# The order of split-precision products in one output tile: triples per k, or all high-part products ahead of the low-part ones

**Profiler page.** The page is one execution under the profiler, slowest core; times in us unless marked ns, Lnnn a source line. Parts: engine busy times, 40 slices in busy tenths (PEclk is TensorE's granted clock), DMA queues, the critical chain, the costliest instruction groups (busy, mean ns, idle before and its releaser), DMA issues.

```text
span 1597.1 us, 28605 instructions
## 1 busy us (share of the span) xinstructions
PE 1532.4 (96%) x11845; PEld 1416.6 (89%) x11845; DVE 1124.1 (70%) x1545; ACT 762.6 (48%) x899; POOL 11.5 (1%) x25
## 2 busy tenths in 40 slices
PE   6999999999999999999999999999999999999897
PEld 3999778899998887899998999988999999998886
DVE  5877884777778876655557556676556666788896
ACT  2422364555333441566344445544434433667785
POOL 0000000000000000000001000000000000000000
PEclk9999999999999999999999999999998999999999
DMA  9454333367777530245567444322433545678993
GB/s 362 164 208 149 142 126 112 127 241 257 289 271 243 188 136 27 106 165 197 203 227 255 159 172 162 142 106 106 153 120 132 188 182 212 259 298 323 361 364 135
DMA packets 43525, 310.28 MB, mean 194 GB/s; under 512 B 5239, under 2 KB 5624, under 8 KB 7000
## 3 DMA queue, kind: packets, MB, share of 16 engines
q1 hardware_dynamic: 41760, 301.75, 51.1%
q0 software_dynamic: 1264, 5.82, 1.1%
q10 hardware_dynamic: 392, 1.12, 0.2%
HBM read 307.63 MB, written 1.05 MB: 193 GB/s over the span
## 4 chain that ended last, share of the span: by engine, by line
PE 75%; DVE 10%; ACT 6%; DMA 4%; issue 3%; ACTq 0%; SPq 0%; POOL 0%; DVEq 0%
PE ps L693 16%; PE ps L695 15%; PE ps L694 15%; ACT whi L1641 3%; DMA raw<-weights_in 2%; DVE wlo L2164 2%; DVE macc L2183 2%; PE ps L937 2%; PE ps L758 1%; PE ps L759 1%; PE ps L763 1%; DMA mstart<-mod_start_in 1%; PE ps L780 1%; PE ps L781 1%; PE ps L782 1%
## 5 line engine op out<-in xcount | busy, mean ns | idle before, releaser
L2164 DVE TENSOR_TENSOR wlo<-raw,whi 128x2048 fp32r<-128x2048 f32 x170 | 388.1, 2289 | 206.6 <-ACT whi L1641 205.3
L1641 ACT ACTIVATE whi<-raw 128x2048 fp32r<-128x2048 f32 x201 | 383.5, 1912 | 191.2 <-PE ps L695 122.7
L693 PE MATMUL ps<-uhi,whi 128*128 128x256 f32 x1496 | 423.6, 283 | 4.1 <-DVE wlo L2166 3.3
L695 PE MATMUL ps<-ulo,whi 128*128 128x256 f32 x1496 | 415.3, 278 | 0.0
L694 PE MATMUL ps<-uhi,wlo 128*128 128x256 f32 x1496 | 415.3, 278 | 0.0
L693 PEld LDWEIGHTS ps<-uhi,whi 128*128 128x128 f32 x1496 | 280.8, 188 | 11.6 <-issue 6.3
L694 PEld LDWEIGHTS ps<-uhi,wlo 128*128 128x128 f32 x1496 | 281.1, 188 | 1.4 <-issue 1.2
L695 PEld LDWEIGHTS ps<-ulo,whi 128*128 128x128 f32 x1496 | 281.1, 188 | 0.1
L693 PE MATMUL ps<-hid_hi,whi 128*128 128x256 f32 x512 | 144.7, 283 | 2.3 <-ACTq L1830 1.6
L2183 DVE SCALAR_TENSOR_TENSOR macc<-raw,csil,macc 128x256 f32<-128x256 f32 x280 | 135.8, 485 | 9.8
L695 PE MATMUL ps<-hid_lo,whi 128*128 128x256 f32 x512 | 142.2, 278 | 0.0
(11 more groups left out here) (557 smaller groups left out, 3010.3 us busy)
## 6 DMA issues: line engine op xcount, KB each, us to landing
raw<-weights_in SPq DMA_DIRECT2D x247, 1024.0 KB, 4.8
y<-weights_in SPq DMA_DIRECT2D x15, 1024.0 KB, 6.3
spare<-weights_in SPq DMA_DIRECT2D x14, 1024.0 KB, 6.3
mstart<-mod_start_in SPq DMA_DIRECT2D x4, 2048.0 KB, 19.2
w1c<-cmp_w_in POOLq DMA_DIRECT2D x1, 2048.0 KB, 13.1
h<-x_in SPq DMA_DIRECT2D x1, 1024.0 KB, 8.2
ctx<-ctx_in SPq DMA_DIRECT2D x1, 1024.0 KB, 29.8
y<-decay_in ACTq DMA_DIRECT2D x1, 1024.0 KB, 4.7
```

The costliest lines, as they stand in the source:

```text
L693: mm(o, w0, x0, start=first, stop=False, **kw)
L695: return mm(o, w0, x1, start=False, stop=last, **kw)
L1641: fn(hi_at(i) if n is None else whi[:, sl, :], raw_at(i) if n is None else raw[:, sl, :], ACT.Copy).then_inc(s("hi_ready"), 1)
L2164: tt(lo_at(i), raw_at(i), f32(hi_at(i)), ALU.subtract).then_inc(s("lo_ready"), 1)
```

**Timings so far.**

| | us | |
|---|---|---|
| time, median of 3 runs | 1600.84 | 1598.51 to 1601.58 |
| the profiled execution | 1598.94 | its span 1597.1 |
| TensorE busy (matmuls) | 1532.4 | 96%, 11845 matmuls |
| TensorE weight loads | 1416.6 | 89%, 11845, beside the matmuls |
| VectorE busy | 1124.1 | 70% |
| ScalarE busy | 762.6 | 48% |
| mean granted TensorE clock | | 0.992 |

**Reference program.**

```python
def squared_relu_mlp(u, w_in, w_out):
    return jnp.square(jax.nn.relu(u @ w_in)) @ w_out
# second block
proj = h @ w_in
...
branch = jnp.einsum("nbsc,ncd->bsnd", ys, w_branch)
merged = jnp.sum(gates * branch, axis=2)
return merged @ w_out
...
hid = silu(einsum("td,edf->etf", t, w_gate)) * einsum("td,edf->etf", t, w_up)
out = einsum("etf,efd->td", hid * combine, w_down)
```

**Patch.**

`mm` is one matmul; `three` is the three of one k. The two other places, the branch by heads and the experts' down projection, are changed in the same way; in the branch by heads the wait for the high part of a head now stands ahead of the high-part products, and that for the low part ahead of the low-part ones. In `tiles` the waits for a part of the input are split likewise. `tiles_hi_first` is left as it was.

```diff
                 for m in range(width):
                     for x_i, (x0, x1) in enumerate(xs):
                         o = bank_of(m, x_i)
+                        wk = lambda w, k: w[:, sl, k * span + m * P:k * span + m * P + P]
+                        tag = x_wait[x_i] if x_wait else None
                         for k in range(kts):
-                            if callable(x_wait):
-                                if m == 0:
-                                    x_wait(k)
-                            elif x_wait and m == 0:
-                                tag = x_wait[x_i] if len(xs) > 1 else x_wait
-                                for c, part in cuts(tag, "lo"):
-                                    if part.start == k:
-                                        pe.wait_ge(*nth(tag, "lo", c + 1))
-                            w = k * span + m * P
-                            ins = three(o, whi[:, sl, w:w + P], wlo[:, sl, w:w + P], x0[:, k0 + k, :], x1[:, k0 + k, :],
-                                        first and k == 0, last and k == kts - 1)
+                            if tag and m == 0:
+                                by_parts("hi", tag, k)
+                            mm(o, wk(whi, k), x0[:, k0 + k, :], start=first and k == 0, stop=False)
+                            mm(o, wk(wlo, k), x0[:, k0 + k, :], start=False, stop=False)
+                        for k in range(kts):
+                            if tag and m == 0:
+                                by_parts("lo", tag, k)
+                            ins = mm(o, wk(whi, k), x1[:, k0 + k, :], start=False, stop=last and k == kts - 1)
...
                         for k in ks:
                             if m == 0:
+                                pe.wait_ge(s("nsa_out_hi"), k + 1)
+                            mm(o, wk(whi, k), yhi[:, MT * n + k, :], start=False, stop=False)
+                            mm(o, wk(wlo, k), yhi[:, MT * n + k, :], start=False, stop=False)
+                        for k in ks:
+                            if m == 0:
                                 pe.wait_ge(s("nsa_out_lo"), k + 1)
-                            ins = three(o, whi[:, sl, w:w + P], ..., yhi[:, MT * n + k, :], ylo[:, MT * n + k, :], False, k == 3 and m % 2 == 1)
+                            ins = mm(o, wk(whi, k), ylo[:, MT * n + k, :], start=False, stop=k == 3 and m % 2 == 1)
...
-                    for k in (2 * half, 2 * half + 1):
-                        ins = three(o, whi[:, sl, w:w + P], wlo[:, sl, w:w + P], ehi[:, k, :], elo[:, k, :], ...)
+                    for k in ks:
+                        mm(o, wk(whi, k), ehi[:, k, :], start=bool(j) and k == 0, stop=False)
+                        mm(o, wk(wlo, k), ehi[:, k, :], start=False, stop=False)
+                    for k in ks:
+                        ins = mm(o, wk(whi, k), elo[:, k, :], start=False, stop=k == 3 and (m % 2 == 1 or j > 0))
```

More of the change, by code:

```diff
@@ L1265, in branch_by_head @@
                             open_bank(ps[:, bank, :], whi[:, sl, 0:P])
+                        wk = lambda w, k: w[:, sl, k * 512 + m * P:k * 512 + m * P + P]
+                        for k in ks:
[3 more added lines that the diff above has]
+                            mm(o, wk(wlo, k), yhi[:, MT * n + k, :], start=False, stop=False)
                         for k in ks:
@@ L1268, in branch_by_head @@
                                 pe.wait_ge(s("nsa_out_lo"), k + 1)
-                            w = k * 512 + m * P
-                            ins = three(o, whi[:, sl, w:w + P], wlo[:, sl, w:w + P], yhi[:, MT * n + k, :], ylo[:, MT * n + k, :], False, k == 3 and m % 2 == 1)
+                            ins = mm(o, wk(whi, k), ylo[:, MT * n + k, :], start=False, stop=k == 3 and m % 2 == 1)
                         if ks[0] and m == 1:
@@ L1340, in dense_down @@
                     o = ps[:, 4 + 2 * j + m // 2, (m % 2) * T:(m % 2 + 1) * T]
-                    for k in (2 * half, 2 * half + 1):
-                        w = k * 512 + m * P
-                        ins = three(o, whi[:, sl, w:w + P], wlo[:, sl, w:w + P], ehi[:, k, :], elo[:, k, :], bool(j) and k == 0, k == 3 and (m % 2 == 1 or j > 0))
+                    ks = (2 * half, 2 * half + 1)
+                    wk = lambda w, k: w[:, sl, k * 512 + m * P:k * 512 + m * P + P]
+                    for k in ks:
[3 more added lines that the diff above has]
+                        ins = mm(o, wk(whi, k), elo[:, k, :], start=False, stop=k == 3 and (m % 2 == 1 or j > 0))
                 used(ins)
```

**Outcome.** The kernel now needs 0.59% less time.

| | before | after |
|---|---|---|
| time, median of 5 runs each | 1598.85 us (1597.80 to 1601.58) | 1591.58 us (1587.82 to 1592.83) |
| ratio | | 0.9941, 95% interval 0.9927 to 0.9955 |
| span of the profiled execution | 1597.1 us | 1586.0 us |
| mean granted TensorE clock | 0.992 | 0.992 |
| TensorE busy (matmuls) | 1532.4 us | 1523.2 us |

The change makes the kernel faster by 0.6% by the ratio in the table; the two medians alone differ by 7.3 us, 0.5%. The profiled execution after took 1587.82 us, the least of its five; its span is 11.1 us shorter than that of before, and TensorE's busy time is 9.2 us shorter.

What follows compares the result with a forecast made beforehand. TensorE was taken to bound the kernel; 6960 moved products times nothing, plus less than 1 us from waits, gave 1600 us, no measurable change. The range was 1590 to 1604 us, leaning faster for a possible 17 us at most.

Steps and rivals of the forecast that it cites:

- TensorE bounds the kernel here: Where the change acts, TensorE was said to be busy 96% of the span; the changed helper's lines are 46% of the chain.
- nothing is removed: Matmuls permuted inside one output tile: none removed or added, each keeping its weight load, 256 columns and bank.
- the waits are worth less than 1 us: Low-part waits moved behind high-part products, in the last head's branch and the context's low part: under 1 us in all.
- 6960 times nothing: The 6960 moved products, about 0.113 us start to start, were said to step alike in both orders: no gain.
- two levels: Second MLP 178 matmuls in 20 us, dense experts 170; fast level's return gains 17 us at most; faster by over 0.2%: 0.25.
- The way to a slower time: Each high-to-low switch slows a fast stretch: 120 us affected, 6 us more, 1607 us; slower by over 0.2%: 0.12.

**Why the prediction was wrong.**

The forecast was 1600 us and no change that can be measured, with a range of 1590 to 1604 us. The time came out at 1591.58 us, inside the range but on its faster side, 7.3 us below the 1598.85 us of before. The main cause: after a break (other work or a wait between two chunks of weights) TensorE often falls into a pace of 118.9 ns from the start of one product to the start of the next, instead of 113.3. The old order, three products for each k in turn (triples), held that pace until the next break, and the new order leaves it within a chunk. Of 6892 such distances between neighbouring products, 2589 were slow before and 763 after. Their cost fell from 14.1 us to 4.0 us, by 10.1 of the 10.4 us by which the time between the first and the last matmul shrank in the two profiled executions.

Point by point:

- That TensorE bounds the kernel here held: the spans of the two profiled executions differ by 11.1 us, and its busy time by 9.2 us.
- That nothing is removed, and that weight loads, transfers and the other engines stay as they are, held: 11845 matmuls and as many weight loads in both, VectorE 1124.1 and 1123.5 us busy, ScalarE 762.6 and 762.3 us.
- That the waits are worth less than 1 us is borne out as far as the runs can tell. With the new order and the waits of before the kernel took 1591.43 us, with the waits moved 1591.58 us, where the runs of one kernel spread over 4 to 5 us. The idle time right behind the branch by heads was 0.26 us in both profiled executions.
- The step that failed is the sum, "6960 times nothing". It compared the two orders where both ran at the fast pace (113.3, 113.4 and 113.1 ns), and took that for the cost everywhere. A bit more than a third of the changed products of before did not run at it, and there the order was worth 10.1 us. What two orders cost must be compared at the level at which they run, and here the order decides how long the slow level lasts.
- The prediction had seen this as a possibility: two levels, 178 and 170 matmuls in 20 us at full clock, low-part products in the new order that never took over 280 ns, the fast level behind them, and up to 17 us if the new order brings the fast pace back. It called this unsettled and gave it a quarter. This is what came about. Its size was 3500 products by 5 ns; there were 2589 at 5.5 ns, and 10.1 of their 14.1 us came back, since a slow stretch still lasts up to 31 steps in the new order. The new order does not keep TensorE from falling into the slow pace: its trace has 42 slow stretches of six steps or more, that of before 32.
- The way to a slower time, that each switch from high to low parts throws a fast stretch back to the slow level, did not show: all 42 slow stretches of the new order begin at a break or one step behind it, and none at such a switch.

That the order is the cause, and not just a coincidence of counts, is shown in both directions and at a very small edit. With triples as before and only two of the 24 products of a full tile exchanged, the kernel took 1588.49 us with 786 slow steps, and 22 of its 39 slow stretches ended with the first exchanged product behind the break. With triples in another constant order for every k it took 1605.81 us with 3622. With the new order in the first tile of each chunk and triples in the rest it took 1590.99 us: most of the triples run fast once something ahead of them has freed the pace.

One belief of mine fell on the way: that any pattern repeated without a change holds the slow pace. In groups of two k (four high-part products, two low-part ones, and again), the same from end to end, the kernel took 1590.28 us with 513 slow steps, and none of its slow stretches was longer than 19. Of the constant patterns tried, the two with three products in a period hold the slow pace, the one with six does not. Why a break ends in the slow pace at one place and in the fast one at another, and which part of the chip makes the cycle, stays open; no run here tells.

**What to carry to other kernels.**

A stream of weight loads and matmuls that is never starved can still run at two paces, here 5% apart, and a group's mean hides it: read the distances between starts, the number of matmuls in windows of equal length at the same clock, or, less sharply, the median duration of one line within a stage. Where a long stream of short matmuls repeats a period of three, try one irregularity for each output tile; two products exchanged in the last k were worth as much here as the whole reordering. Other shapes and other streams were not tried. When two orders are compared ahead of time, compare them in the stretches where the old one is slow, not where it is at its best.

**What the runs showed of the hardware.**

The slow pace of triples is a cycle of six steps, in ns 118, 118, 117, 124, 119, 117, and a stretch of it lasts up to 287 steps, 34 us, in which VectorE begins 18 operations of up to 2.3 us. Every slow stretch of six steps or more begins at a break or one step behind it, and not every break begins one: the changed products stand in 94 uninterrupted rows before and in 95 after, of which 32 and 42 begin slow. In groups of two k all 41 slow stretches end at the same place of the pattern, behind the first high-part product that follows two low-part ones, 35 of them after 6, 12 or 18 steps; with all high-part products first, 29 of the 36 that end by themselves end where the high-part products alternate. In both paces a weight load starts 3 ns behind the matmul ahead of it; the difference lies between the weight load's start and its own matmul's, 110 ns (median) at the fast pace and 115 at the slow one. The durations of weight loads don't tell the paces apart, 188 and 187 ns (median, kernel before). The mean clock of the kernel is 0.992 before and after, and the windows with 170 and with 178 matmuls were both granted 1.00.

The Trainium skill, page "TensorE: Matmul & The Clock Gate", section "Back-to-back issue gap", says that the spacing in a real stream of weight loads and matmuls is set by both operations together, and for a matmul by itself at the 2.4 GHz level gives N / 2.4 + 2.5 ns. For 256 columns that is 109.2 ns, an estimate by that page; the traces here have 113.3 ns at the fast pace and 118.9 at the slow one for the same columns, and the measurement decides. That both operations set the spacing agrees with the rows: a weight load starts 3 ns behind the matmul ahead of it, and its own matmul 110 or 115 ns behind the load.
